# Hybrid attention and gating layer on eight cores: attention denominators from pre-added blocks, first scores joined to the supertile before, a seed per supertile

**Profiler page.** The page is one execution under the profiler, slowest core; times in us unless marked ns, Lnnn a source line. Parts: engine busy times, 40 slices in busy tenths (PEclk is TensorE's granted clock), DMA queues, the critical chain, the costliest instruction groups (busy, mean ns, idle before and its releaser), DMA issues.

```text
span 504.1 us, 10158 instructions; the slowest of 8 cores (501.7 to 504.1 us)
## 1 busy us (share of the span) xinstructions
PE 487.0 (97%) x3434; PEld 241.3 (48%) x3434; DVE 323.2 (64%) x472; ACT 331.0 (66%) x576; POOL 179.6 (36%) x219
## 2 busy tenths in 40 slices
PE   7799999999999999999999999999999999999994
PEld 3683455444544445444554445444454445444442
DVE  2679976645686278544786267463678457756875
ACT  3515975967496666757587577766658764747965
POOL 1104735513306023621246014461244823543132
PEclk9999999999999999999999999999999999999997
DMA  7999799187325723391318513494132404310115
GB/s 191 337 321 333 202 148 336 76 198 198 108 76 82 177 85 126 126 239 55 127 66 170 182 44 126 140 225 138 44 126 83 85 0 168 109 60 2 48 79 209
DMA packets 44403, 71.16 MB, mean 141 GB/s; under 512 B 27584, under 2 KB 27840, under 8 KB 44352
## 3 DMA queue, kind: packets, MB, share of 16 engines
q1 hardware_dynamic: 42912, 68.17, 44.5%
q0 software_dynamic: 1152, 2.10, 3.1%
q10 hardware_dynamic: 288, 0.24, 0.1%
HBM read 49.53 MB, written 16.78 MB: 132 GB/s over the span
## 4 chain that ended last, share of the span: by engine, by line
PE 86%; DMA 5%; DVE 3%; ACT 2%; issue 2%; POOL 0%; SPq 0%; ACTq 0%; DVEq 0%; POOLq 0%
PE pp L579 41%; PE pp L856 21%; PE pp L654 10%; PE pp L789 3%; PE pp L623 3%; DMA xe<-w_in 3%; DMA xa<-x 2%; PE pp L741 2%; PE pp L784 2%; PE pp L746 1%; PE pp L699 1%; DVE w_all L512 1%; PE pp L550 1%; DVE LR L815 0%; DVE st_bn L663 0%
## 5 line engine op out<-in xcount | busy, mean ns | idle before, releaser
L579 PE MATMUL pp<-xT,w_all 128*128 128x512 bf16 x1056 | 236.6, 379 | 1.8 <-ACT zsT L607 1.3
L579 PEld LDWEIGHTS pp<-xT,w_all 128*128 128x128 bf16 x1056 | 101.4, 98 | 125.2 <-issue 6.4
L856 PE MATMUL pp<-w_out_bf,mixT 128*128 128x512 bf16 (+1 forms) x520 | 116.9, 376 | 0.0
L843 POOL TENSOR_TENSOR xe<-xe,bout_sb 128x1024 f32<-128x1024 f32 x28 | 65.9, 2357 | 61.0 <-DVE mixT L710 27.1
L856 PEld LDWEIGHTS pp<-w_out_bf,mixT 128*128 128x128 bf16 x520 | 49.0, 98 | 56.8 <-issue 1.0
L860 DVE TENSOR_TENSOR xe<-pp,xe 128x512 f32<-128x512 f32 x56 | 38.2, 687 | 45.1 <-PE pp L856 44.8
L752 ACT ACTIVATE PT<-pp 128x1536 bf16<-128x1536 f32 x32 | 46.3, 1447 | 19.6 <-PE pp L746 19.6
L654 PE MATMUL pp<-w_all,xT 128*128 128x512 bf16 x224 | 51.5, 379 | 0.3 <-DVE xT L557 0.3
L868 ACT ACTIVATE junk<-xe 128x1024 bf16<-128x1024 f32 x28 | 29.7, 1061 | 25.3 <-DVE xe L860 25.2
L874 DVE SCALAR_TENSOR_TENSOR xe<-xe,st_fr,gf_sb 128x1024 f32<-128x1024 f32 x28 | 37.2, 1328 | 13.5 <-POOL st_fr L872 10.5
L809 ACT ACTIVATE LR<-pp,esink 128x128 f32<-128x128 f32 x128 | 36.6, 376 | 8.9 <-PE pp L789 8.9
(11 more groups left out here) (87 smaller groups left out, 602.6 us busy)
## 6 DMA issues: line engine op xcount, KB each, us to landing
xa<-x SPq DMA_DIRECT2D x32, 512.0 KB, 7.1
xe<-x SPq DMA_DIRECT2D x28, 512.0 KB, 3.4
out<-xe SPq DMA_DIRECT2D x28, 512.0 KB, 2.7
xe<-w_in SPq DMA_DIRECT2D x12, 512.0 KB, 13.6
mixT<-w_in SPq DMA_DIRECT2D x10, 512.0 KB, 16.1
w_out_bf<-w_out POOLq DMA_DIRECT2D x8, 256.0 KB, 10.1
out<-w_all SPq DMA_DIRECT2D x4, 256.0 KB, 2.7
LR<-sgu_wT SPq DMA_DIRECT2D x1, 512.0 KB, 18.3
```

Of the source, the lines that this page charges most:

```text
L579: ins = e.matmul(bank(h), lhsT=w_all[:, cb, k, :], rhs=xT[:, xb, k, :], start=(k == 0), stop=(k == 7))
L843: G.op("pool", lambda e: e.tensor_tensor(out=buf[:, s, :], in0=buf[:, s, :], in1=bout[:], op=ALU.add), reads=["c_bout"], writes=[key], cos ...
L856: ins = e.matmul(bank(h)[:, 0:width], lhsT=mixT[:, mb, ec, tt * 128:(tt + 1) * 128], rhs=w_out[:, ec, cols], start=(ec == 0), stop=(ec == 7))
```

**Old kernel.**

| | before |
|---|---|
| time, median of 3 runs | 506.05 us (504.99 to 507.13) |
| the profiled execution: time, span | 505.65 us, 504.1 us |
| spans of the eight cores | 501.7 to 504.1 us |
| granted clock of TensorE, by core | 0.993 to 0.998 |
| busy: TensorE, VectorE, ScalarE, GpSimd | 487.0 (97%), 323.2 (64%), 331.0 (66%), 179.6 us (36%) |
| TensorE's share of the chain that ended last | 86% |
| input projection products (L579) | 1056, 236.6 us busy |
| output projection products (L856) | 520, 116.9 us busy |
| quarter products with ones (L784) | 126 recorded, 8.9 us busy |

**Task.**

```python
def banded_sink_attention(q, k, v, sinks):
    nb = S // BLOCK                                   # blocks of 128 queries, band of 256 keys
    scores = jnp.einsum('bnqhgd,bnkhd->bnhgqk', qb, kb).astype(jnp.float32) * scale
    in_window = (diff >= 0) & (diff < WINDOW)
    scores = jnp.where(valid[None, :, None, None], scores, NEG_INF)
    m = jnp.maximum(jnp.max(scores, axis=-1, keepdims=True), sink)
    p = jnp.exp(scores - m)
    probs = p / (jnp.sum(p, axis=-1, keepdims=True) + jnp.exp(sink - m))
    out = jnp.einsum('bnhgqk,bnkhd->bnqhgd', probs.astype(vb.dtype), vb)
    return out.reshape(B, S, ATTN_WIDTH)
```

**Modification.** Denominators: the exponential now writes a tile of its own, ET, and the masked weights go to PT. Two additions on VectorE per block (not in block 0) put into ET, for the full pieces, the sum of the piece and the quarter that belongs to its queries, on 64 partitions each. The denominator products take the summed full pieces from ET, and the quarter products with ones go. Order: the first scores of supertiles 2 to 7 are issued with the last value products of the supertile before (CHAIN; bound together as one group for supertiles 3 to 7); supertile 1 joins SGU_ALONE, where scores, value products and mixing are separate groups. Seeds: the jitter of each supertile's operations is drawn from a seed of its own.

```diff
--- before.py
+++ after.py
@@ -28,7 +28,8 @@
 PB_SINK, PB_LNB, PB_LNG, PB_BV, PB_MK, PB_MC, PB_W = 0, 4, 8, 12, 140, 332, 396
 
 
-SGU_ALONE = (0, NS - 1)
+SGU_ALONE = (0, 1, NS - 1)
+CHAIN = range(1, NS - 1)
 BLK_X, BLK_Y, BLK_Z = (0, 2), (1, 4), (3, 5)
 
 
@@ -54,7 +55,7 @@
 LAST = {4: ((512, 512), (None, None), 0), 3: ((512, 512), ("pool", "pool"), 512), 2: ((512, 512), ("pool", "pool"), 512),
         1: ((512, 256, 256), ("dve", "dve", "dve"), 640)}
 
-SEED = 300
+SEEDS = (33433, 300, 13108, 300, 300, 300, 300, 63561)
 JITTER = 0.04
 
 
@@ -76,7 +77,7 @@
 
 class Op:
     __slots__ = ("alts", "deps", "alloc", "uses", "prio", "phase", "gate", "mode", "dsem", "kb", "n", "left", "outs",
-                 "eng", "fn", "fin", "index", "dval", "nready", "final", "after", "port", "follow")
+                 "eng", "fn", "fin", "index", "dval", "nready", "final", "after", "port", "follow", "section")
 
     def __init__(self):
         self.outs = []
@@ -90,6 +91,7 @@
         self.ops = []
         self.lw = {}
         self.rd = {}
+        self.section = 0
 
     def op(self, eng, fn, reads=(), writes=(), cost=0.1, prio=0.0, alloc=(), uses=(), phase=None, gate=None, mode=None,
            dsem=None, kb=0, final=False, after=(), port=False, behind=(), lead=None):
@@ -123,6 +125,7 @@
         if lead is not None:
             lead.follow.append(o)
         o.n = len(self.ops)
+        o.section = self.section
         o.final = final
         for k in reads:
             self.rd.setdefault(k, []).append(o)
@@ -138,12 +141,12 @@
     ENGS = ("pe", "act", "dve", "pool", "sp")
     CAPS = {"S": 3, "V": 4, "P": 4, "Q": 4}
 
-    def __init__(self, graph, warm, warmed, seed=0):
+    def __init__(self, graph, warm, warmed, seeds):
         self.g, self.warm, self.warmed = graph, warm, warmed
 
-        rng = np.random.default_rng(seed)
+        draws = [np.random.default_rng(s).uniform(-1.0, 1.0, len(graph.ops)) for s in seeds]
         for o in graph.ops:
-            by = JITTER * rng.uniform(-1.0, 1.0) if seed else 0.0
+            by = JITTER * draws[o.section][o.n]
             o.prio += by if o.prio > OPENING and o.dsem is None else 0.0
 
     def run(self):
@@ -417,6 +420,7 @@
         vs_f = sb("vs_f", [128, 3, 512], F32)
         vln = sb("vln", [128, 4, 512], BF16)
         PT = sb("PT", [128, 2, 1536], BF16)
+        ET = sb("ET", [128, 2, 1536], BF16)
         LR = sb("LR", [128, 2, 512], F32)
         mixT = sb("mixT", [128, 2, 8, 512], BF16)
         sgt = sb("sgt", [128, 2, 512], F32)
@@ -724,10 +728,12 @@
         def blk(i):
             return slice(i * 256, (i + 1) * 256)
 
-        def scores(n, lead=None):
+        def scores(n, lead_st=None):
 
             st, j = n // 4, n % 4
-            qb, p2, ph, v0 = st % 2, n % 2, 3 * st + PH_EXP, st + 0.1 * j
+            ahead = j == 0 and lead_st is not None
+            qb, p2, ph = st % 2, n % 2, 3 * (lead_st if ahead else st) + PH_EXP
+            v0 = lead_st + 0.4 if ahead else st + 0.1 * j
             h = Bank("S", 3)
             cur, prev = (st % 3) * 4 + j, ((n - 1) // 4 % 3) * 4 + (n - 1) % 4 if n else (st % 3) * 4 + j
 
@@ -748,15 +754,22 @@
                 return ins
             kn = {n // 4 % 3, max(n - 1, 0) // 4 % 3}
             o = G.op("pe", mms, reads=[("qT", qb, c) for c in range(4)] + [("kT", k) for k in kn], cost=0.45, alloc=[h],
-                     prio=v0 - 10, mode=("row", "quad"), gate=ph, lead=lead)
-            G.op("act", lambda e: e.activation(out=PT[:, p2, :], in_=banks_of(h).rearrange("p a b -> p (a b)"), func=AF.Exp, scale=0.125),
-                 uses=[h], writes=[("PT", p2)], cost=1.47, prio=v0 - 0.5, phase=ph)
+                     prio=v0 - 10, mode=("row", "quad"), gate=ph)
+            G.op("act", lambda e: e.activation(out=ET[:, p2, :], in_=banks_of(h).rearrange("p a b -> p (a b)"), func=AF.Exp, scale=0.125),
+                 uses=[h], writes=[("ET", p2)], cost=1.47, prio=v0 - 0.5, phase=ph)
 
             def mul(e):
-                v = PT[:, p2, :].rearrange("p (i c q) -> p i c q", i=6, c=4)
+                v, raw = (t[:, p2, :].rearrange("p (i c q) -> p i c q", i=6, c=4) for t in (PT, ET))
                 m = mask6.rearrange("p (i q) -> p i q", i=6).unsqueeze(2).to_broadcast([128, 6, 4, 64])
-                return e.tensor_tensor(out=v, in0=v, in1=m, op=ALU.mult)
-            G.op("dve", mul, reads=[("PT", p2), "c_mask"], writes=[("PT", p2)], cost=1.0, prio=v0 - 0.5, port=True)
+                return e.tensor_tensor(out=v, in0=raw, in1=m, op=ALU.mult)
+            G.op("dve", mul, reads=[("ET", p2), "c_mask"], writes=[("PT", p2)], cost=1.0, prio=v0 - 0.5, port=True)
+            if n:
+                for rows, where in ((slice(64, 128), BLK_X), (slice(0, 64), BLK_Y)):
+                    def fold(e, rows=rows, where=where):
+                        at, z = (t[rows, p2, :].rearrange("p (i q) -> p i q", i=6) for t in (ET, PT))
+                        pick, rest = (slice(w[0], w[1] + 1, w[1] - w[0]) for w in (where, BLK_Z))
+                        return e.tensor_tensor(out=at[:, pick], in0=z[:, pick], in1=z[:, rest], op=ALU.add)
+                    G.op("dve", fold, reads=[("PT", p2), ("ET", p2)], writes=[("E", p2, where)], cost=0.4, prio=v0 - 0.5, port=True)
             scored[n] = o
             return o
 
@@ -765,7 +778,7 @@
             mb, p2 = st % 2, n % 2
             ph = 3 * st + PH_EXP
             v0 = st + 0.1 * j
-            if j == 0:
+            if n not in scored:
                 scores(n)
             hv = Bank("V", 2)
             cur, prev = (n // 4 % 3) * 4 + j, ((n - 1) // 4 % 3) * 4 + (n - 1) % 4
@@ -777,7 +790,7 @@
                 def weights(what, slot, r, g):
                     return ones64[r, :] if what else v_r[r, slot, g * 64:(g + 1) * 64]
 
-                for what in range(2):
+                for what in range(1 if n else 2):
                     for kh, slot in ((0, cur), (1, prev)) if n else ((0, cur),):
                         r = slice(kh * 64, (kh + 1) * 64)
                         for g in range(2):
@@ -786,13 +799,13 @@
                 for what in range(2):
                     for qh, where, slot in ((1, BLK_X, cur), (0, BLK_Y, prev)) if n else ((1, BLK_X, cur),):
                         for g in range(2):
-                            ins = e.matmul(half(qh, what, g), lhsT=weights(what, slot, slice(0, 128), g), rhs=PT[:, p2, blk(where[g])],
+                            ins = e.matmul(half(qh, what, g), lhsT=weights(what, slot, slice(0, 128), g), rhs=(ET if what and n else PT)[:, p2, blk(where[g])],
                                            start=n == 0 and what == 0, stop=True, skip_group_check=True)
                 return ins
             kn = {n // 4 % 3, max(n - 1, 0) // 4 % 3}
-            G_op = dict(reads=[("PT", p2), "ones64"] + [("v", k) for k in kn], cost=0.75, alloc=[hv], mode=("quad", "col"))
-            if j < 3:
-                lead = scores(n + 1)
+            G_op = dict(reads=[("PT", p2), ("ET", p2), "ones64"] + ([("E", p2, BLK_X), ("E", p2, BLK_Y)] if n else []) + [("v", k) for k in kn], cost=0.63, alloc=[hv], mode=("quad", "col"))
+            if j < 3 or st in CHAIN:
+                lead = scores(n + 1, st)
                 if st in SGU_ALONE:
                     G.op("pe", mmpv, prio=v0 - 11, **G_op)
                 else:
@@ -983,6 +996,7 @@
         qkv(0)
         gate_part(0)
         for st in range(NS):
+            G.section = st
             if st + 1 < NS:
                 for tt in range(4):
                     square_x(st + 1, tt)
@@ -1010,7 +1024,7 @@
         for tt in range(4):
             out_tile(4 * (NS - 1) + tt)
 
-        sched = Scheduler(G, warm, warmed, SEED)
+        sched = Scheduler(G, warm, warmed, SEEDS)
         order = sched.run()
         global _MAKESPAN, _ORDER
         _MAKESPAN, _ORDER = sched.makespan, order
```

**Forecast.** The prediction took TensorE to bound the kernel; 3.4 us for removed products + 0.6 for joined pairs - 0.8 for mode changes - 0.3 for additions = 2.9 us, with a little for order, from 506.05 to 502.8 us (500.3 to 505.6).

**Outcome.** Run time stayed within half a per cent, down by 0.27%.

The changed kernel takes 504.48 us (median) against 506.24 us: a ratio of 0.9973, interval 0.9962 to 0.9984, so 0.8 to 1.9 us faster. The likeliest case had been 502.8 us. Medians here are of all executions of a kernel; ratios, their intervals and means of cores leave out the executions in which the cores of a die ran at a lower granted clock.

What follows compares the result with a forecast made beforehand.

Steps and rivals of the forecast that it cites:

- TensorE bounds it, and work taken off comes off nearly one for one: From 80 to 460 us TensorE is busy for 379.15 of 380 us, so removed work shortens the time nearly fully.
- The price of the quarter products, 31 x 0.11 = 3.4 us: In 31 of 32 blocks, dropping four quarter products with ones saves 0.11 us each, in all 3.4 us.
- Changes of tiling mode about cancel: Joined pairs in five supertiles save 0.6 us; four to eight more mode changes for supertile 1 cost 0.5 to 1.0 us.
- In the middle there is room; some tenths may be lost: VectorE, about 38% free from 80 to 460 us, absorbs 62 additions; some tenths may be lost from 69 to 80 us.
- The length of an addition: Each of the 62 additions on VectorE was estimated at 0.35 to 0.4 us, 22 to 25 us in all.
- The new seeds: a microsecond or so either way; the order about cancels: New seeds reorder everything, opening and end too: a microsecond or so either way; tiling mode changes saved and added about cancel.
- 0.6 us saved: In five supertiles, last value products go behind the next's first scores, each saving a 0.12 us change of tiling mode.
- 0.8 us given back: Supertile 1 kept in separate groups adds four to eight mode changes of 0.12 us, 0.5 to 1.0 us.
- the sum of 2.9 us: The gain forecast from all priced terms: 3.4 + 0.6 - 0.8 - 0.3 = 2.9 us.
- a little for the new order: A small unpriced gain from the reordering, added to the 2.9 us to reach 502.8 us.
- The rival of the forecast: Additions lengthen exponential to value products by 0.8 us; TensorE waits 0.2 us per block, 6 us, ending at 509 us; slower 0.11.

Runs made afterwards that it cites:

- the denominators part alone: Changed kernel with additions in and quarter products out, but seed 300 throughout, no scores issued ahead, supertile 1 as before; 516.76 us, ratio 1.0203 to the kernel before.
- the order part alone: Changed kernel with the old denominators (quarter products back, no additions), keeping scores ahead, supertile 1 apart and new seeds; 508.63 us, ratio 1.0035 to the kernel before.

**Why the prediction was right in direction and wrong in size.**

The forecast was 502.8 us (500.3 to 505.6), a gain of 3.25 us from 506.05 us; measured was 504.48 against 506.24 us, by the ratio a gain of 1.4 us (0.8 to 1.9). The gain that failed to come was mostly given back as work on VectorE, which the forecast had priced at 0.3 us.

**Main cause of the measured outcome.** The products that were taken off TensorE are worth 2.5 us, and the additions that replace them on VectorE cost 1 to 2 us of it. Leaving the quarter products with ones out of the old kernel, in its own order and with nothing in their place, took 2.5 us off (1.6 to 3.4). Cutting the new additions from 512 to 4 columns in the changed kernel, again in its own order, took 2.1 us off (0.9 to 3.3). The sum, by the ratios times 506.2 us, is 2.5 us for the products, another 1.0 us between the two kernels without that work on VectorE, one in the old order (503.97 us) and one in the new (502.94 us; their intervals overlap), and 2.1 us back for the additions: a gain of 1.4 us. The mean span of the eight cores, which scatters less (standard error about 0.1 us), went from 502.85 us to 500.55 us with the products left out, 500.63 us with the whole change and 499.53 us with the whole change and short additions. By it the products are worth 2.3 us, the new order 1.0 us, and the additions cost 1.1 us, about half of what the products are worth.

**"TensorE bounds it, and work taken off comes off nearly one for one": right.** With the products left out TensorE's work behind the first scores fell from 430.5 to 427.5 us, and the time by 2.5 us.

**The price of the quarter products, 31 x 0.11 = 3.4 us: right to within the measurement, rather high.** Quarters behind full products went from 0.34 to 0.23 us, as forecast; the traces show 3.0 us less work of TensorE, of which waits elsewhere took back 0.5 us.

**"Changes of tiling mode about cancel": right.** TensorE's timelines show 41 groups of small products between full ones in both kernels, and as many places where value products follow scores (21). A detail was wrong: the saving of about 0.12 us comes only where value products stand behind scores (1.45 us for scores, values and mixing together, against 0.56 us for scores alone and 1.02 us for values and mixing alone); where scores stand behind values the group takes 1.35 to 1.39 us, which is no less than the 0.79 and 0.56 us of the two apart. The Trainium skill ("TensorEngine Tiling (Array Packing)", section "Key Properties") says that a change of mode drains the engine; the traces fit that, with about 0.12 us for a change here.

**"In the middle there is room; some tenths may be lost": the step that failed.** The forecast took 0.3 us for the additions, to be lost between 69 and 80 us; they cost 1.1 us on the average core and 2.1 us (0.9 to 3.3) on the slowest. The claim holds for the later part of the middle and fails for its start. Set against the same kernel with short additions, product by product, the changed kernel is 1.5 us behind at 185 us and 1.7 us at the end, so nearly the whole cost falls before 185 us. VectorE's share of free time doesn't tell the two parts apart: on core 0 it is busy for 72% of the time from 80 to 185 us, where TensorE is without a product for 2.85 us, and for 71% from 185 to 460 us, where TensorE never is. Each addition lies between the exponential and the value products, so what it adds matters only where TensorE arrives early.

The length of an addition was also taken too small: 0.35 to 0.4 us each and 22 to 25 us in all, against a median of 0.42 us, a mean of 0.57 us and 35.4 us in all on core 0. While GpSimd adds the output bias (2.4 us each) an addition is held up, to as much as 2.46 us.

TensorE's waits behind the first scores grew from 1.3 us to 2.4 us per core, and with the additions cut to 4 columns they were back at 1.3 us. Not all of it is the way over the additions: in front of value products the waits grew from 0.5 to 1.1 us and fell to 0.3 us with short additions; another 0.5 us is the wait of four cores for a transposed input (a DMA), which takes 0.02 us per core in the kernel before and none with short additions. The runs don't show whether the additions cause that one. On core 2 it lasted 2.04 us and the granted clock was 0.57 for 4 us behind it, which made this core's work 1.5 us longer than the others'. The traces have 0.6 us more work with the full additions, of which this is 0.2 us; the rest isn't explained.

**"The new seeds: a microsecond or so either way; the order about cancels": wrong as a way of counting.** The order was taken for a small term that is added: 0.6 us saved, 0.8 us given back, and 0.35 us between the sum of 2.9 us and the forecast for "a little for the new order". The runs show that it can't be added: the denominators part alone made the kernel 2.0% slower (516.76 us), the order part alone 0.35% slower (508.63 us), and both together 0.27% faster. With the denominators part alone TensorE waited 10.1 us per core, mostly at two places at the end of one supertile (2.5 and 3.4 us on core 0), where value products that waited for additions stood next in its order. The additions themselves are 0.9 us of the 8.3 us from the last scores to their value products there; exponential, mask product and queueing on ScalarE and VectorE make up most of it. With the additions in and the new seeds, undoing only the scores ahead cost 1.8% (513.14 us), undoing only the separation of supertile 1's groups 2.8% (518.48 us), and undoing both no more than that (518.74 us); putting back the one seed cost 0.55% (507.59 us). The rival of the forecast, "the additions lengthen the way and TensorE waits, 509 us", thus named the right mechanism for the denominators part, but too small, and spread over all blocks (0.2 us each) where the runs show it at few places: it is what happens without the new order.

**What stays open.** With the work on VectorE left out or cut short the new order is better by 1.0 us on the average core (500.55 against 499.53 us), while by the slowest core the intervals overlap (503.97 and 502.94 us). With the old denominators it isn't better. But every kernel here is one order out of the many that the scheduler's random draws can give. Whether first scores ahead, supertile 1 apart or a lucky draw deserves the credit in general, and whether another draw would have served the denominators part alone, wasn't run; in these orders the traces show where the waits went.

**What to carry to other kernels.**

A saving on the bounding engine that is paid for on another must be priced by where the new work lies in the chain between two operations of the bounding engine, not by the other engine's share of free time: here that share was the same, 28 and 29%, in the part where nearly the whole price was paid and in the part where hardly any of it was. In a kernel that a list scheduler orders, the parts of a change are not terms of a sum: time each part in an order that is held fixed, by leaving out products or shrinking operations while their estimated costs stay, or the order's own effect (here up to 2.8%) hides what is asked. When the slowest core scatters too much for small terms, the mean of the cores over many executions can tell them apart. Work that lengthens a chain should come with an earlier start of the chain.

**What the runs showed of the hardware.**

TensorE's clock. With the denominators part alone, TensorE waited 2.50 us at 140 us and again 3.37 us; the granted clock was 0.65 of full speed from 140 to 150 us and 0.84 from 150 to 160 us, with products at the lower of its two levels (1.2 and 2.4 GHz): a group of four products took 0.64 us in place of 0.41 us. The mean clock of the cores was 0.987 against 0.996 for the kernel before, and the work behind the first scores was 431.0 us instead of about 428 us. So 10 us of waits came with some 3 us more work. In the changed kernel, with waits of under 1.2 us on core 0, the clock stayed at 1.00 in the middle stretch; on core 2 it was 0.57 from 176 to 180 us, behind a wait of 2.04 us.

VectorE against GpSimd. An operation of VectorE with two SBUF inputs that starts behind one of GpSimd's waits it out: 3.10 us for a mask product that otherwise takes 0.95 us, 2.2 us for an addition of 4 columns that otherwise takes 0.157 us.
